# Shift products that read the condition column 128 times: an adaLN product of a hybrid encoder layer on 8 cores

## The chip, the cores and the metric

The kernel runs on the 8 cores of one Trainium2 chip, one program with a slice of the sequence for each core. There are no collectives: every core works on its own. The metric is the device time of the slowest core in microseconds (us).

## What is computed

One layer of an encoder trunk over 1024 tokens of width 1024, all in float32. A conditioning vector c makes six vectors (shift, scale and gate for two sub-layers), and the first sub-layer's input is normalised, scaled and shifted with them before one wide projection. What matters here:

```python
cond = jax.nn.silu(c)                       # (1, 1024)
mod = cond @ ada_w[l] + ada_b[l]            # (1, 6 * 1024)
sh1, sc1, g1, sh2, sc2, g2 = jnp.split(mod, 6, axis=-1)
h = modulate(rms_norm(x, norm_mix_g[l]), sh1, sc1)   # h * (1 + sc1) + sh1
proj = h @ w_in0
...
x = x + g1[:, None, :] * mix
h = modulate(rms_norm(x, norm_ffn_g[l]), sh2, sc2)
x = x + g2[:, None, :] * conv_ffn(h, ...)
```

Between the projection and the feed-forward part lie sliding-window attention and an RWKV-7 recurrence in chunks.

## The kernel before, in words

Each core computes 128 tokens of output and, since the recurrence needs the tokens before, projects the keys and values of 1024 positions. Channels lie on partitions, tokens along the free axis. Every engine has its own stream of instructions, and semaphores order them by hand; nothing is planned by a scheduler.

The start, which the change touches:

- **SyncE** (lines 250 to 283) issues all loads on one queue: `vec` (small vectors, the condition among them), the four quarters of the input `X`, the first two weight tiles `wraw`, and then for t = 0 to 7 in turn a tile of `adat` (128 rows of the scale part of `ada_w`, turned; line 260) and a tile of `adas` (the shift part, 128 output channels; line 272). Both have four buffers. The tile of `adas` for t waits until product t - 4 is done (`ada_mm`), that of `adat` until VectorE has used the one four before (`ada_used`). The other tiles of `adat` and the other weights follow.
- **ScalarE** makes `ccol = silu(c)`, a tile of 128 x 8 (line 332), one column per 128 channels. It splits weights into an fp32r high part (`whi`, line 344), and for each t it writes the modulated input twice: rounded to fp32r in `HI` (line 356) and in full in `X` (line 357).
- **TensorE** first spreads the condition over all partitions: ones times a diagonal of `ccol`, 8 matmuls of 128 columns (line 1117), and then sums squares (line 1121). Then come the **shift products**: `shift_mm(t)` (line 1126) multiplies the eight 128 x 128 blocks of `adas` for t with the eight columns of `ccol` and accumulates in one column of bank 6 or 7. It waits for its tile and for the coefficient of two products before (`coef`), which frees the bank. In the trace each of its 8 fp32 matmuls is two records with a weight load each, so a product has 16. `pre_block(n, k)` (line 1133) is an **input block**: for tile k of the modulated input 6 fp32r matmuls of 512 columns for an output tile n (high times high, high times low, low times high). The loop at line 1145 issues products 0 to 3, then, from k = 0 on, the blocks of k for n = 0 and 1, with one more product ahead of each of the next blocks until all eight are done. A block waits for `h_lo`. After that come the output tiles n = 2 to 8 with eight blocks each (line 1155), each waiting for `wlo_made`, and the **own tiles** (line 1196): fp32 matmuls of 130 to 256 columns.
- **VectorE** runs in one order (line 677): adaLN row t + 2 (`ada`, line 644: a row product of `adat` with the spread condition, which gives 128 channels of the scale), normalise X of t + 1 (line 651), the coefficients of t + 1 (lines 656 and 659; the second reads column 0 of the product's bank and adds the bias), and the fp32r **remainder** of t (`LO`, line 669), which gives `h_lo`. Then follow five adaLN rows for each of the first output tiles (line 687).
- **GpSimd** makes the low part of each weight (`wlo`, line 1036) once its high part is there.

The change stands in one line of `shift_mm`, which the loop at line 1145 calls.

Of the kernel before, what the change touches and what calls it, by code (L numbers as in the profile page):

```python
# [23 lines left out]
P = 128  # L24
D = 1024
S = 1024
KT = D // P
# [71 lines left out]
def build(nc, xF, xown, adaw0, adaw, vecs, consts, wpre, wown, loraw, wout, wffn, out):  # L99
    with ExitStack() as ctx:  # L100
        sems = {}

        def sem(name):
            if name not in sems:
                sems[name] = ctx.enter_context(nc.semaphore(name))
            return sems[name]

        def need(eng, name, count):

            if count > 0:  # L110
                eng.wait_ge(sem(name), count)
# [8 lines left out]
        def row(start, end, limit, *parts):  # L120

            made, o = [], start
            for name, shape, *dt in parts:
                made.append(at(name, o, shape, *dt))
                words = 1
                for n in shape[1:]:
                    words *= n
                o += -(-words // 8) / 32.0
            assert o <= limit, (parts[0][0], o, limit)
            return made  # L130


        vec, omu, mod, modA, omka, ccol, sbias = row(0, 0, 4, ("vec", [P, V_N]), ("omu", [P, NPRE + 1 + NJ]),
            ("mod", [P, NADA]), ("modA", [P, 2 * KT]), ("omka", [P, 1]), ("ccol", [P, KT]), ("sbias", [P, KT]))
# [10 lines left out]
        sqt, rstd, sqa, adas = row(156, 0, 192, ("sqt", [P, 2, S]), ("rstd", [P, S]), ("sqa", [P, S]), ("adas", [P, 4, D]))  # L145
# [56 lines left out]
        ps = ctx.enter_context(nc.psum_tensor("ps", [P, 8, HALF], F32))  # L202
# [905 lines left out]
        def _(pe):  # L1108
            def mm(dst, lhsT, rhs, start=True, stop=True):
                return pe.matmul(dst, lhsT, rhs, start=start, stop=stop, skip_group_check=True)  # L1110
# [5 lines left out]
            for k in range(KT):  # L1116
                last = mm(ps[:, k // 4, k % 4 * P:(k % 4 + 1) * P], ones, junk[:, k * P:(k + 1) * P], start=(k % 4 == 0))
            last.then_inc(sem("cond"), 1)
            pe.wait_ge(sem("sq_sum"), KT - 1)
            for hf in range(2):  # L1120
                last = mm(ps[:, 4 + hf, :], ones, sqa[:, hf * HALF:(hf + 1) * HALF])
# [4 lines left out]
            def shift_mm(t):  # L1126
                pe.wait_ge(sem(f"adas_in{t % 4}"), 16 * (t // 4 + 1))
                need(pe, "coef", t - 1)
                for k in range(KT):
                    last = mm(ps[:, 6 + t % 2, 0:1], adas[:, t % 4, k * P:(k + 1) * P], ccol[:, k:k + 1], start=(k == 0), stop=(k == KT - 1))  # L1130
                last.then_inc(sem("ada_mm"), 1)

            def pre_block(n, k):
# [11 lines left out]
            for t in range(KT + AHEAD):  # L1145
                if t < KT:
                    shift_mm(t)
                if t >= AHEAD:
                    pe.wait_ge(sem("wlo_made"), 2)
                    pe.wait_ge(sem("h_lo"), t - AHEAD + 1)  # L1150
                    for n in range(2):
                        pre_block(n, t - AHEAD)
# [66 lines left out]
            for hf in range(2):  # L1219
                last = mm(ps[:, 4 + hf, :], blk, asq[:, hf * HALF:(hf + 1) * HALF])  # L1220
            last.then_inc(sem("qn_mm"), 1)
            pe.wait_ge(sem("lora_ev"), 4)
            for e in range(QCH):
                last = pe.transpose(ps[:, V_BANK, e * P:(e + 1) * P], av[:, e * CH:e * CH + P], ident)
# [314 lines left out]
            for c in range(NCH):  # L1539
# [4 lines left out]
                if c == 0:  # L1544
                    pe.wait_ge(sem("wd"), NU * NCP)
                    pe.wait_ge(sem("g2c"), 1)
                    for i in range(KT):
                        last = mm(ps[:, 4 + i // 4, i % 4 * P:(i % 4 + 1) * P], g2c[:, i, :], ident, start=(i % 4 == 0))
# [16 lines left out]
            for i in range(KT):  # L1565
                last = pe.transpose(ps[:, 4 + i // 4, i % 4 * P:(i % 4 + 1) * P], x1[:, i, HALO:], ident)
# [138 lines left out]
```

## Time and profile before

| | us |
|---|---|
| median of 3 runs | 656.57 |
| lowest and highest run | 655.34, 656.68 |
| the profiled execution, span of the slowest core (4) | 654.1 |
| spans of the eight cores | 651.7 to 654.1 |
| TensorE busy, matmuls | 610.0 (93%) |
| VectorE, ScalarE, GpSimd busy | 436.8, 327.0, 195.4 |

The profile records one execution. Its own time is told as the span from the first to the last instruction of each core; the runs' times are some 2.5 us longer than the longest span. Times in rows count from the start of the span. PE is TensorE's matmuls, PEld its weight loads, DVE VectorE, ACT ScalarE, POOL GpSimd and SP SyncE, whose queue is SPq. All matmuls of the helper have line 1110, so they are told apart by their tiles: `ps<-ccol,adas` are the shift products, `ps<-HI,whi`, `ps<-LO,whi` and `ps<-HI,wlo` the input blocks, `ps<-X,wring` the own tiles. PEclk is TensorE's granted clock as a share of 2.4 GHz; before its first change in a trace it is printed as 1.00.

### The profile page before, as it was taken

To read this page: it belongs to the slowest core of one execution; us is meant where nothing else is said; L and a number is where in the kernel's file an instruction comes from. 1 tells how busy PE (TensorE), PEld (TensorE's weight loads), DVE (VectorE), ACT (ScalarE), POOL (GpSimd) and SP (SyncE) were. 2 spreads that over 40 slices of the span, in tenths; PEclk is the share of its full clock that TensorE was granted. 3 is DMA by queue.
4 is the path that set the end of the run, shared out by engine and by line. 5 is a ranking of instruction groups with operands and counts; after the bars stand their busy time and mean duration, and the time that the engine had idled before them with its cause. 6 is when DMAs were issued, how large, how long until landed. Compare 5 with 4: busy or idle time off the path is not lost.

```text
span 654.1 us, 10781 instructions; the slowest of 8 cores (651.7 to 654.1 us)
## 1 busy us (share of the span) xinstructions
PE 610.0 (93%) x4055; PEld 522.0 (80%) x4055; DVE 436.8 (67%) x874; ACT 327.0 (50%) x603; POOL 195.4 (30%) x155
## 2 busy tenths in 40 slices
PE   0699999999878999999999999999998899999997
PEld 0598888889747788877878788887887799999995
DVE  2897777744688767866687667674652437777775
ACT  4565111113748676685748667664631453333331
POOL 0300213110237252534335133533000054334441
PEclk9869999999967999999999999999999988888887
DMA  8995698954100010000100010000205399999300
GB/s 238 345 337 160 193 292 300 275 182 156 51 0 1 10 66 1 2 9 1 66 2 1 1 65 2 2 1 2 98 1 193 122 315 341 334 346 348 126 1 32
DMA packets 16546, 82.02 MB, mean 125 GB/s; under 512 B 1648, under 2 KB 2416, under 8 KB 13680
## 3 DMA queue, kind: packets, MB, share of 16 engines
q1 hardware_dynamic: 16496, 81.34, 37.8%
q8 instruction: 33, 0.54, 0.3%
q14 instruction: 17, 0.14, 0.1%
HBM read 80.81 MB, written 0.52 MB: 124 GB/s over the span
## 4 chain that ended last, share of the span: by engine, by line
PE 86%; DVE 5%; ACT 3%; DMA 3%; issue 1%; SPq 1%; DVEq 0%; ACTq 0%
PE ps L1110 82%; DMA adas<-adaw 3%; PE ps L1192 2%; PE ps L1382 1%; DVE sh L838 1%; SPq L254 0%; ACT L557 0%; PE ps L1253 0%; DVE sm L800 0%; SPq L260 0%; DVE sm L806 0%; DVE sb_s L793 0%; ACT XR L467 0%; DVE pe__109 L817 0%; SPq L272 0%
## 5 line engine op out<-in xcount | busy, mean ns | idle before, releaser
L1110 PEld LDWEIGHTS ps<-h,slot 128*128 128x128 f32 x704 | 96.1, 218 | 3.5 <-issue 1.7
L1110 PE MATMUL ps<-h,slot 128*128 128x130 f32 x704 | 96.5, 304 | 1.5 <-DVE h L992 1.5
L1104 POOL TENSOR_TENSOR dlo<-slot,dhi 128x1024 fp32r<-128x1024 f32 x22 | 52.0, 2364 | 133.4 <-ACT dhi L597 133.4
L467 ACT ACTIVATE XR<-ps 128x512 fp32r<-128x512 f32 x144 | 78.9, 597 | 11.2 <-PE ps L1110 9.3
L644 DVE SCALAR_TENSOR_TENSOR junk<-adat,cond 128x1024 f32<-128x1024 f32 x40 | 60.9, 1522 | 18.0 <-DMA adat<-adaw 16.2
L876 DVE TENSOR_TENSOR Pm<-ps,con 128x256 fp32r<-128x256 f32 x80 | 33.6, 422 | 39.1 <-PE ps L1110 38.2
L838 DVE SCALAR_TENSOR_TENSOR sh<-sh,pend,ps 64x64 f32<-64x64 f32 x128 | 35.6, 278 | 35.1 <-PE ps L1110 32.9
L1083 POOL TENSOR_TENSOR Tr<-Tr,con 128x256 fp32r<-128x256 f32 x32 | 23.2, 726 | 114.7 <-DVE Tr L888 114.7
L1110 PE MATMUL ps<-XR,Pm 128*128 128x256 f32 (+1 forms) x320 | 55.7, 297 | 0.0
L1036 POOL TENSOR_TENSOR wlo<-wraw,whi 128x1024 fp32r<-128x1024 f32 x9 | 23.8, 2651 | 99.9 <-ACT whi L344 99.9
L602 ACT ACTIVATE gu<-ps,vec 128x128 f32<-128x128 f32 x44 | 17.8, 454 | 57.8 <-PE ps L1110 57.8
L1110 PE MATMUL ps<-HI,whi 128*128 128x512 f32 x144 | 45.8, 400 | 0.0
L1110 PEld LDWEIGHTS ps<-XR,Pm 128*128 128x128 f32 x320 | 44.2, 196 | 1.6 <-issue 1.6
L1110 PE MATMUL ps<-LO,whi 128*128 128x512 f32 x144 | 45.2, 396 | 0.0
L1110 PE MATMUL ps<-HI,wlo 128*128 128x512 f32 x144 | 45.2, 396 | 0.0
L1110 PE MATMUL ps<-Pm,XR 128*128 128x128 f32 x256 | 43.0, 292 | 1.5 <-DVE Pm L876 1.5
L1020 DVE TENSOR_TENSOR alo<-gu,ahi 128x128 fp32r<-128x128 f32 x22 | 43.3, 1969 | 0.8
L1110 PEld LDWEIGHTS ps<-Pm,XR 128*128 128x128 f32 x256 | 35.3, 200 | 7.1 <-issue 4.8
L457 ACT ACTIVATE vu<-ps 64x128 f32<-64x128 f32 x64 | 17.5, 273 | 40.5 <-PE ps L1110 40.0
L1110 PE MATMUL ps<-kb,ar 64*128 64x256 f32 x128 | 35.5, 400 | 1.9 <-DVE sb_s L793 1.0
L1008 DVE SCALAR_TENSOR_TENSOR gu<-ps,vec,gu 128x128 f32<-128x128 f32 x44 | 15.2, 346 | 32.1 <-ACT gu L602 32.1
L845 DVE CAST XR<-ps 128x512 fp32r<-128x512 f32 x48 | 32.8, 684 | 2.7 <-PE ps L1110 1.5
(237 smaller groups left out, 1350.8 us busy)
## 6 DMA issues: line engine op xcount, KB each, us to landing
slot<-wffn SPq DMA_DIRECT2D x22, 1536.0 KB, 20.6
adat<-adaw SPq DMA_DIRECT2D x40, 512.0 KB, 7.6
wring<-wown SPq DMA_DIRECT2D x5, 1024.0 KB, 6.7
wraw<-wpre SPq DMA_DIRECT2D x9, 512.0 KB, 6.4
X<-xF SPq DMA_DIRECT2D x4, 1024.0 KB, 12.5
adas<-adaw SPq DMA_DIRECT2D x8, 512.0 KB, 14.9
wo<-wout SPq DMA_DIRECT2D x4, 1024.0 KB, 5.9
con<-consts SPq DMA_DIRECT2D x1, 736.0 KB, 10.9
```

The lines of the kernel that those rows point to most:

```text
L457: act.activation(vu[ip % 2][HALVES[1], c, :], ps[HALVES[1], 6, 0:P], ACT.Copy).then_inc(sem("u"), 1)
L467: act.activation(XR[:, 4 * g + 2 * b:4 * g + 2 * b + 2, :, :].rearrange("p a b c -> p (a b c)"), ps[:, 2 * g + b, :], ACT.Copy).then_inc(s ...
L602: act.activation(gu[:, 2 * (f % 2) + p, :], ps[:, f % 4, p * TOK + HALO:(p + 1) * TOK], ACT.Identity, bias=vec[:, c + 3:c + 4], scale=vec[ ...
L644: dve.scalar_tensor_tensor(out=junk[:, :], in0=adat[:, n % 4, :], scalar=1.0, in1=cond[:, :], op0=ALU.mult, op1=ALU.mult, accum_out=mod[:, ...
L838: dve.scalar_tensor_tensor(out=sh[d, c + 1, d], in0=sh[d, c, d], scalar=pend[ip % 3][d, c:c + 1], in1=ps[d, 6, 2 * P + d.start:2 * P + d.s ...
L845: dve.tensor_copy(XR[:, 4 * g + 2:4 * g + 4, :, :].rearrange("p a b c -> p (a b c)"), ps[:, 2 * g + 1, :]).then_inc(sem("xr_b"), 1)
L876: dve.tensor_tensor(firsts(Pm[lev][:, G4[g], :], lev), firsts(quad(4 + g), lev), firsts(bc(cm(C_LEV + lev), 4), lev), ALU.mult).then_inc(s ...
L1020: dve.tensor_tensor(alo[:, f % 3, :], gu[:, 2 * (f % 2), :], ahi[:, f % 3, :].bitcast(F32), ALU.subtract).then_inc(sem("act_made"), 1)
L1036: pool.tensor_tensor(wlo[n % 3][:, :], wraw[n % 3][:, :], whi[n % 3][:, :].bitcast(F32), ALU.subtract).then_inc(sem("wlo_made"), 1)
L1083: pool.tensor_tensor(Tr[par][:, qs, :], Tr[par][:, qs, :].bitcast(F32), bc(ident, 2), ALU.add).then_inc(sem("t0"), 1)
L1104: pool.tensor_tensor(dlo[:, f % 4, :], slots[f % RING][:, 2 * D:], dhi[:, f % 4, :].bitcast(F32), ALU.subtract).then_inc(sem("dlo"), 1)
L1110: return pe.matmul(dst, lhsT, rhs, start=start, stop=stop, skip_group_check=True)
```

## The change

The moving operand of the shift products becomes the same column of `ccol` read 128 times by a step of zero along the free axis, and the output becomes 128 equal columns of the bank. Nothing else is touched: the same waits, weights, order and readers.

```diff
@@ -1127,7 +1127,7 @@
                 pe.wait_ge(sem(f"adas_in{t % 4}"), 16 * (t // 4 + 1))
                 need(pe, "coef", t - 1)
                 for k in range(KT):
-                    last = mm(ps[:, 6 + t % 2, 0:1], adas[:, t % 4, k * P:(k + 1) * P], ccol[:, k:k + 1], start=(k == 0), stop=(k == KT - 1))
+                    last = mm(ps[:, 6 + t % 2, 0:P], adas[:, t % 4, k * P:(k + 1) * P], ccol[:, k:k + 1].to_broadcast([P, P]), start=(k == 0), stop=(k == KT - 1))
                 last.then_inc(sem("ada_mm"), 1)
```

## Rows read from the trace of the kernel before

**Rows 1.** The page: its first line, and the chain that ended last, by line.

```profile
span 654.1 us, 10781 instructions; the slowest of 8 cores (651.7 to 654.1 us)
...
PE ps L1110 82%; DMA adas<-adaw 3%; PE ps L1192 2%; PE ps L1382 1%; DVE sh L838 1%; SPq L254 0%; ACT L557 0%; PE ps L1253 0%; DVE sm L800 0%; SPq L260 0%; DVE sm L806 0%; DVE sb_s L793 0%; ACT XR L467 0%; DVE pe__109 L817 0%; SPq L272 0%
```

**Rows 2.** Timeline of core 4, TensorE: start, us, line, tiles, count, idle time before.

```profile
18.49 3.44 PE L1110 MATMUL ps<-junk,con 128*128 128x128 f32 x16 [18.49 <-DVE junk L637]
23.67 1.98 PE L1110 MATMUL ps<-sqa,con 128*128 128x512 f32 x4 [1.74 <-DVE sqa L625]
...
29.44 10.59 PE L1110 MATMUL ps<-ccol,adas 128*128 128x1 f32 x48 [1.15 <-DMA adas<-adaw]
39.89 1.20 PE L1110 MATMUL ps<-HI,whi 128*128 128x512 f32 x2
...
45.15 1.94 PE L1110 MATMUL ps<-ccol,adas 128*128 128x1 f32 x16
46.95 0.71 PE L1110 MATMUL ps<-HI,whi 128*128 128x512 f32 x2
...
49.80 1.84 PE L1110 MATMUL ps<-ccol,adas 128*128 128x1 f32 x16
51.50 0.72 PE L1110 MATMUL ps<-HI,whi 128*128 128x512 f32 x2
```

**Rows 3.** Windows of core 4: length, busy (count) PE, PEld, DVE, ACT, POOL; clock; DMA.

```profile
28.00:29.40 1.40, 0.29 (x3) 0.20 (x2) 1.30 (x1) 0.00 (x0) 1.40 (x1) 0.60 1.03 339
...
37.00:39.00 2.00, 2.00 (x11) 2.00 (x11) 1.97 (x8) 0.36 (x2) 0.00 (x0) 0.50 1.00 336
...
46.00:47.00 1.00, 1.00 (x11) 1.00 (x10) 0.30 (x2) 0.00 (x0) 0.00 (x0) 1.00 1.04 391
```

**Rows 4.** Window of core 2, the same columns.

```profile
26.00:39.50 13.50, 13.50 (x65) 13.48 (x64) 13.31 (x24) 8.16 (x8) 3.23 (x1) 0.50 0.98 336
```

**Rows 5.** Timeline of core 3, TensorE.

```profile
23.62 3.78 PE L1110 MATMUL ps<-sqa,con 128*128 128x512 f32 x4 [1.29 <-DVE sqa L625]
...
126.10 0.74 PE L1110 MATMUL ps<-HI,whi 128*128 128x512 f32 x2 [0.43 <-POOL wlo L1036]
```

**Rows 6.** Timeline of core 4, TensorE, two own tiles of 132 columns.

```profile
168.72 3.77 PE L1110 MATMUL ps<-X,wring 128*128 128x132 f32 x32
```

**Rows 7.** Timeline of core 4, SyncE's queue: the issue of the weights of product 3.

```profile
16.45 1.30 SPq L272 DMA_DIRECT2D adas<-adaw  x1
```

**Rows 8.** The tile adas on core 4: its eight transfers from issue to landing.

```profile
DMA to landing us min/median/max: 8.2/14.9/20.0
```

**Rows 9.** Timeline of core 4, VectorE.

```profile
34.41 0.15 DVE L659 TENSOR_TENSOR mod<-ps,vec 128x1 f32<-128x1 f32 x1
...
34.87 1.23 DVE L669 TENSOR_TENSOR LO<-X,HI 128x1024 fp32r<-128x1024 f32 x1
36.01 1.22 DVE L644 SCALAR_TENSOR_TENSOR junk<-adat,cond 128x1024 f32<-128x1024 f32 x1
...
38.76 1.22 DVE L669 TENSOR_TENSOR LO<-X,HI 128x1024 fp32r<-128x1024 f32 x1
...
61.16 1.23 DVE L669 TENSOR_TENSOR LO<-X,HI 128x1024 fp32r<-128x1024 f32 x1
...
63.76 1.23 DVE L669 TENSOR_TENSOR LO<-X,HI 128x1024 fp32r<-128x1024 f32 x1
```

**Rows 10.** Window of core 4 up to the own tiles, columns as in rows 3.

```profile
60.00:147.80 87.80, 87.80 (x391) 72.82 (x392) 61.53 (x79) 17.96 (x17) 18.17 (x7) 1.00 0.75 234
```

**Rows 11.** Spans and mean granted clock of the cores.

```profile
core 3: 653.0 us, clock 0.943
```

**Rows 12.** Timeline of core 3, VectorE: the first and the last remainder.

```profile
35.27 1.22 DVE L669 TENSOR_TENSOR LO<-X,HI 128x1024 fp32r<-128x1024 f32 x1
...
63.21 1.23 DVE L669 TENSOR_TENSOR LO<-X,HI 128x1024 fp32r<-128x1024 f32 x1
```

**Rows 13.** The chain of core 3 between 100 and 148 us, by line.

```profile
by line: PE ps L1110 45.9%; DMA adat<-adaw 28.6%; DVE junk L644 15.9%; DMA wraw<-wpre 14.5%; POOL wlo L1036 5.0%; ACT whi L344 2.2%; issue 0.7%; SPq L260 0.7%; DVEq L643 0.0%
```

## The prediction

> **What bounds the kernel now.** I read the page first: line 1110, the helper through which the matmuls go, holds 82% of the chain that ended last, so TensorE bounds nearly everything [rows 1]. Then TensorE's timeline of the slowest core, core 4, over the first 65 us, where the shift products lie. One product is 8 matmuls, 16 records. Products 1 to 3 start at 29.44 and end as the first input block starts, at 39.89: 3.48 us each. That block takes until 45.15, so 5.26. From there a round is one product (49.80 to 51.50, so 1.70) and one block (46.95 to 49.80, so 2.85), and nothing idles [rows 2]. The windows say why the first part is twice as slow as the second: the granted clock is 0.50 of full, so 1.2 GHz, while TensorE is busy for 2.00 of 2.00 us, and 1.00, so 2.4 GHz, from 46 us on, behind a block of 512-column matmuls [rows 3].
>
> Core 2 shows what one-column products do: there they run from 26.0 to 39.5 without a pause, 13.50 us busy of 13.50, at 0.50 throughout [rows 4]. There are 128-column fp32 matmuls at the start too, the 16 records that spread the condition (line 1117). On core 4 they take 3.44 us, 215 ns each, and the next four records, of 512 columns, take 1.98 us, where on core 3 the same four take 3.78: on core 4 the clock had risen behind 3 us of 128-column products, on core 3 it rose later [rows 2, 5]. Their operand is a diagonal, nearly all zeros, so what the columns hold is no bar.
>
> **The change, part by part.** No instruction is added or removed: 64 matmuls (8 products of 8) stream 128 columns in place of 1 into a bank that nothing else uses then, and VectorE still reads column 0.
>
> *A product at 2.4 GHz.* With one column it is 1.70 us, 106 ns a record, set by the weight loads and not by streaming [rows 2]. No row has 128 columns read by a step of zero. The nearest are the own tiles, 132 columns and fresh weights for each matmul: 32 records, two products' worth, in 3.77 us [rows 6]. Half of that is 1.89 with the tail of the last matmul in it. Less a tail of some 0.27 it is 109 ns a record, and scaled to 128 columns 106: the stream hides behind the weight load that follows. Bounds: 0 to +0.19 us a product. I take +0.05, since among products that follow work without a pause the tail is covered. For the five behind which the path runs (3 to 7) that is 0.25, at most 0.95. A gain is excluded, as all weight loads stay.
>
> By the Trainium skill (TensorE: Matmul & The Clock Gate, "Back-to-back issue gap") a matmul of up to 64 columns costs about 60 cycles and one of 128 costs 134; as an estimate, 74 cycles for each of 16 records are 0.5 us a product and 2.5 us for five, and the sum below would be 2.3 us smaller. The own tiles speak against it.
>
> *At 1.2 GHz.* 215 ns a record with 128 columns (line 1117) against 3.48 / 16 = 218 with one [rows 2]: nothing.
>
> *The clock.* Product 0 and those after it now stream densely. Either the level stays at 2.4 GHz, or it falls in a wait for a transfer and rises again during products 1 and 2, which at the lower level would run back to back as those of line 1117 did.
>
> *What then decides product 3.* Its weights: the transfer was issued at 16.45, and the slowest landing of these eight is 20.0 us, so 36.45 [rows 7, 8]. The DMA engines are full [rows 3], so it won't come sooner than now. The coefficient that frees product 3's bank is made at 34.56 [rows 9]. So product 3 starts at 36.45 at the latest, about when it does now (29.44 + 2 x 3.48 = 36.40), and what is won lies behind it: 36.45 + 1.70 + 2.85 = 41.00 for the start of product 4 in place of 45.15, so 4.15 us. Bounds: if the transfer lands sooner, the coefficient at 34.56 gives 6.0; if the level rises only as the first block starts, 2.4 (5.26 less 2.85).
>
> *Behind it.* Rounds of 4.55 as now. VectorE must follow: from one fp32r remainder to the next it takes 3.89 us (34.87 to 38.76), so five rounds with an adaLN row each, then one without (less 1.22), then 2.60 as now (61.16 to 63.76): the last remainder ends at 36.10 + 24.7 = 60.8 in place of 64.99 [rows 9]. TensorE wants it for its eighth block, at 41.00 + 3 x 4.55 + 1.70 + 3 x 2.85 = 64.9: 4 us to spare. If that cover went, each later remainder would hold up a block.
>
> *Sum.* 4.15 - 0.25 = 3.9 us on core 4, carried to the end: TensorE is busy for all of the 87.8 us up to 147.8 [rows 10], and what follows waits for semaphores, not for a fixed time. Core 4 goes from 654.1 to 650.2. Core 3 is at 653.0 [rows 11]. There TensorE already waits 0.43 us at 126.10 for the low part of a weight [rows 5], which comes behind VectorE's adaLN rows, and these start with the last remainder: at 36.49 + 24.7 = 61.2 in place of 64.44, so 3.2 us sooner and no more [rows 12]. Core 3 ends at 649.8, and core 4 stays last. The profiled execution has no time but its span, 654.1; the median of the runs, 656.57, lies 2.5 above. I take the 3.9 from the median: **652.7**.
>
> **The rivals.**
>
> *The level falls between products and returns late.* For: it fell at about 28.3 [rows 3], behind product 0 and in the wait for product 1's weights, and the next transfers may make TensorE wait as long again. If product 3 then runs at 3.48 and only the block is quicker, 2.4 - 0.25 gives 654.4; a rise during product 3 gives about 653.5.
>
> *The stream of weights swallows it.* Core 3's chain between 100 and 148 us is for over half transfers, adaLN rows and a split, not TensorE [rows 13]. If these come only half of 3.2 us sooner, core 3 ends at 651.4 and is last: 653.9; if not at all, at 653.0: 655.5.
>
> *Nothing happens to the clock.* Equal columns, or products with waits between, might not raise it. Against: the zeros of line 1117. The block stays at 5.26: 656.6. The Trainium skill (TensorE: Matmul & The Clock Gate, "What's actually happening") says that the gate is set by how busy TensorE has lately been. Read as occupancy, core 2's one-column products are as busy as can be, and more columns could change nothing; the 0.50 in their row disagrees with that reading.
>
> *Slower: the stream does not hide.* A read by a step of zero may come on top of the weight load. Place: products 3 to 7. Price: 16 x 106 ns = 1.70 us each, 8.5 in all, less 4.15: +4.35, 660.9. It decides from 4.15 / 5 = 0.83 us a product on, 52 ns a record. Against: the own tiles' 109 ns; for: none of them has a step of zero.
>
> **How the numbers follow.** Forecast 0.58, with a range of its own of 650.4 to 654.0; late return 0.13; weight stream 0.12; nothing 0.10; slower 0.07. A measurement of this kernel can tell about 0.2%, 1.3 us, from no change. Faster by more (below 655.3): 0.58 + 0.13 + 0.10 of the stream's case = 0.81; within: 0.10 + 0.02 = 0.12; slower 0.07. The range, below: 4.8 us won on the slowest core (a transfer 0.65 sooner, columns free) and 1.3 for the spread of the runs shown: 650.5, taken as 650.4. Above: the late return with the columns at their upper bound (2.4 - 0.95 = 1.45) gives 655.1, the stream's worst 655.5; taken as 655.9. Left out are nothing (0.10) and slower (0.07).
>
> **What would show it.** In the changed profile: granted clock 1.00 from 38 us on at the latest, not from 46; the first input block at 2.7 to 2.9 us and not 5.26; products 4 to 7 at 1.7 to 1.8; product 4 at about 41 on core 4; the first own tile near 144 where it was at 147.8; from there to the end the same time. Products over 2.5 us at clock 1.00 would prove the slower rival; 0.50 up to 45 us the empty one; longer waits for low parts the stream's. I am wrong if product 4 starts before 40 or after 43, or if what is won by 147 us is not there at the end.

## The result and the profile after

The changed kernel took 651.88 us (median of six runs, 651.23 to 652.44), the kernel before 656.55 us in the same session: a ratio of 0.9932, with a 95% interval of 0.9908 to 0.9956. Executions in which the cores of one die ran slower than the rest are left out of every ratio and every pair of times below.

The page of the changed kernel: its first line and the chain that ended last, by line; then the spans of three cores.

```profile
span 650.7 us, 10781 instructions; the slowest of 8 cores (646.4 to 650.7 us)
...
PE ps L1110 68%; DMA adat<-adaw 8%; DVE junk L644 4%; PE ps L1192 2%; DVE X L651 1%; PE ps L1382 1%; DMA wraw<-wpre 1%; DVE sh L838 1%; SPq L264 0%; ACT L557 0%; POOL wlo L1036 0%; SPq L254 0%; PE ps L1253 0%; DVE sm L800 0%; DVE sm L806 0%
```

```profile
core 3: 646.4 us, clock 0.953
core 4: 646.8 us, clock 0.954
...
core 6: 650.7 us, clock 0.949
```

The slowest core is now core 6. Core 4, the slowest before, is 7.3 us shorter and core 3 6.6 us [rows 1, 11], of which only a part is the change's, as the span of one core differs from one execution to the next (630.0 to 634.1 us for core 0 in five executions of the first experiment below); where core 4's other part comes from is told at the end of this section. Line 1110 has 68% of the chain in place of 82% [rows 1], and transfers of `adat` and VectorE's adaLN rows (line 644) hold 12%; below it is seen where.

TensorE's timeline of core 4, which answers to [rows 2]:

```profile
23.22 3.78 PE L1110 MATMUL ps<-sqa,con 128*128 128x512 f32 x4 [1.29 <-DVE sqa L625]
26.80 4.19 PE L1110 MATMUL ps<-ccol,adas 128*128 128x128 f32 x32
32.34 2.05 PE L1110 MATMUL ps<-ccol,adas 128*128 128x128 f32 x16 [1.35 <-DMA adas<-adaw]
35.55 2.05 PE L1110 MATMUL ps<-ccol,adas 128*128 128x128 f32 x16 [1.16 <-DMA adas<-adaw]
37.36 0.70 PE L1110 MATMUL ps<-HI,whi 128*128 128x512 f32 x2
...
40.21 1.94 PE L1110 MATMUL ps<-ccol,adas 128*128 128x128 f32 x16
41.91 0.71 PE L1110 MATMUL ps<-HI,whi 128*128 128x512 f32 x2
...
44.76 1.95 PE L1110 MATMUL ps<-ccol,adas 128*128 128x128 f32 x16
```

Read three things here. Products 2 and 3 (products 0 and 1 are the row of 32 records) no longer follow without a pause: TensorE waits 1.35 and 1.16 us for their weights, and each is over in 2.05 us with the tail of its last matmul. The first input block takes from 37.36 to 40.21, so 2.85 us in place of 5.26. And product 4 holds TensorE for 1.70 us (40.21 to 41.91), to the hundredth what the one-column product held it; the 1.94 of the record has the tail of the last matmul in it. Product 4 starts 4.94 us sooner on core 4, and 3.86 to 5.23 us sooner over the eight cores, 4.67 in the mean. Not all of this is the change's: SyncE issued product 3's weights at 15.81 on core 4 where the kernel before had 16.45, and over the eight cores 0.30 us sooner in the mean, before any shift product ran.

Windows of core 4, as in [rows 3] and [rows 10] (length, busy time and count of PE, PEld, DVE, ACT and POOL, granted clock, DMA share, GB/s); then that of core 2 in the stretch of [rows 4], with one of its products:

```profile
37.00:39.00 2.00, 2.00 (x13) 1.74 (x12) 1.97 (x8) 0.36 (x2) 0.00 (x0) 1.00 0.98 346
60.00:142.70 82.70, 82.70 (x366) 68.50 (x365) 62.39 (x73) 14.96 (x15) 17.17 (x7) 1.00 0.79 255
```

```profile
26.00:39.50 13.50, 10.20 (x74) 9.16 (x73) 13.31 (x23) 7.50 (x7) 3.65 (x2) 1.00 1.00 335
```

```profile
28.80 2.05 PE L1110 MATMUL ps<-ccol,adas 128*128 128x128 f32 x16 [1.30 <-DMA adas<-adaw]
```

Core 2 is the plainest pair of rows in this study. Before, TensorE was busy for 13.50 of 13.50 us at a granted clock of 0.50. Now it is busy for only 10.20 of them and the clock is 1.00 throughout, and it gets 74 matmul records done where it had done 65.

A printed 1.00 alone proves little this early, since a trace prints it until the clock's first change: on core 4 the four records at 23.22 still take 3.78 us, nearly twice the 1.98 of [rows 2], under a printed 1.00. So the durations decide. A product in 2.05 us and a first block in 2.85 are those of the upper level, and on core 4 the level rose during products 0 and 1, whose 32 records take 4.19.

The last remainder of VectorE on core 4, in place of the one that started at 63.76 [rows 9]:

```profile
59.70 1.23 DVE L669 TENSOR_TENSOR LO<-X,HI 128x1024 fp32r<-128x1024 f32 x1
```

What became of the gain between the products and the own tiles is seen from a difference: from the start of product 4 to the first own tile it is 102.53 us on cores 1, 3, 4 and 7 (core 4: 40.21 to 142.74). On core 5 it is 0.43 longer, on core 2 1.18, on core 0 1.64 and on core 6 2.62. Core 6, TensorE, with the waits, then its first own tile; the total of these waits from the view of waits; and its chain from 65 to 146 us, to be held against [rows 13]:

```profile
88.02 0.73 PE L1110 MATMUL ps<-HI,whi 128*128 128x512 f32 x2 [0.67 <-POOL wlo L1036]
...
110.40 0.73 PE L1110 MATMUL ps<-HI,whi 128*128 128x512 f32 x2 [0.32 <-POOL wlo L1036]
...
122.32 0.73 PE L1110 MATMUL ps<-HI,whi 128*128 128x512 f32 x2 [0.75 <-POOL wlo L1036]
...
144.21 5.99 PE L1110 MATMUL ps<-X,wring 128*128 128x256 f32 x27
```

```profile
PE ps L1110 <- POOL wlo L1036: 1.7, 3, 0.7
```

```profile
by line: DMA adat<-adaw 36.5%; PE ps L1110 29.4%; DVE junk L644 19.5%; DMA wraw<-wpre 8.5%; POOL wlo L1036 2.9%; SPq L264 1.6%; ACT whi L344 1.3%; issue 0.7%; SPq L260 0.4%; DVEq L643 0.1%
```

Core 6 won 4.54 us up to product 4 and gave 2.62 back to the stream of weights: 1.7 in three named waits for a low part, the other 0.9 around the same three waits, where the matmuls before and behind the gap take 0.97, 0.61 and 1.04 us more than elsewhere, waits included. Over the eight cores the latest first own tile moved from 147.99 to 144.21, 3.78 us.

That is only a part of why core 6 is last. Core 0 has its first own tile as late, at 144.11, and ends 1.9 us sooner. From the first own tile to its end core 6 takes 506.5 us, core 0 504.7 and core 4 504.1. The granted clock differs there; cores 4 and 6 between 180 and 240 us:

```profile
180.00:240.00 60.00, 54.62 (x357) 43.56 (x356) 45.07 (x96) 41.77 (x79) 30.83 (x30) 0.90 0.06 21
```

```profile
180.00:240.00 60.00, 54.99 (x329) 44.24 (x328) 45.38 (x96) 40.39 (x80) 27.16 (x27) 0.84 0.06 21
```

In the kernel before, this last part took 504.8 to 506.3 us over the cores. It was longest on core 4 (506.3, clock 0.86 in the same window), which for that reason ended last. So 2.2 of the 7.3 us by which core 4 is shorter lie behind the first own tile.

### The profile page after: what moved, and what is told of

It reads as the page before. It is cut to its first block, busy times and chain, and to the rows that moved or that the text cites. A ratio compares the mean times of both kernels' runs of the same rounds, so it can differ in the third digit from the quotient of the medians.

```text
span 650.7 us, 10781 instructions; the slowest of 8 cores (646.4 to 650.7 us)
## 1 busy us (share of the span) xinstructions
PE 605.4 (93%) x4055; PEld 517.0 (79%) x4055; DVE 440.7 (68%) x874; ACT 327.0 (50%) x603; POOL 195.5 (30%) x155
## 4 chain that ended last, share of the span: by engine, by line
PE 71%; DVE 11%; DMA 9%; ACT 4%; issue 3%; SPq 1%; POOL 0%; DVEq 0%; ACTq 0%
PE ps L1110 68%; DMA adat<-adaw 8%; DVE junk L644 4%; PE ps L1192 2%; DVE X L651 1%; PE ps L1382 1%; DMA wraw<-wpre 1%; DVE sh L838 1%; SPq L264 0%; ACT L557 0%; POOL wlo L1036 0%; SPq L254 0%; PE ps L1253 0%; DVE sm L800 0%; DVE sm L806 0%
## 5 line engine op out<-in xcount | busy, mean ns | idle before, releaser
L644 DVE SCALAR_TENSOR_TENSOR junk<-adat,cond 128x1024 f32<-128x1024 f32 x40 | 62.9, 1573 | 15.9 <-DMA adat<-adaw 13.8
L1110 PE MATMUL ps<-kb,ar 64*128 64x256 f32 x128 | 37.3, 416 | 1.9 <-DVE sb_s L793 1.0
L344 ACT ACTIVATE whi<-wraw 128x1024 fp32r<-128x1024 f32 x9 | 9.4, 1056 | 53.0 <-DMA wraw<-wpre 53.0
```

What stands on the lines that cost most here:

```text
L644: dve.scalar_tensor_tensor(out=junk[:, :], in0=adat[:, n % 4, :], scalar=1.0, in1=cond[:, :], op0=ALU.mult, op1=ALU.mult, accum_out=mod[:, ...
```

## The experiments

The theory: 128 columns keep the clock at its upper level or bring it there during products 0 to 3, their streaming hides behind the weight loads, and what is won is limited first by the transfer of product 3's weights and later by the stream of weights. The rivals: the gain comes from products 4 to 7; the step of zero or the contents matter; any 128-column work of TensorE would do.

In these runs the granted clock of the feed-forward stage was 1.00 where it was 0.81 in the result (the last section has the rows), so all times are some 17 us shorter, and each is held against the kernel before on its own chip, at about 638.5 to 638.9 us.

**Products 0 to 3 alone.**

```diff
+                    wide = P if t < 4 else 1
-                    last = mm(ps[:, 6 + t % 2, 0:P], adas[:, t % 4, k * P:(k + 1) * P], ccol[:, k:k + 1].to_broadcast([P, P]), ...
+                    last = mm(ps[:, 6 + t % 2, 0:wide], adas[:, t % 4, k * P:(k + 1) * P], ccol[:, k:k + 1].to_broadcast([P, wide]), ...
```

> Products 0 to 3 read 128 columns, products 4 to 7 one. If the gain is the clock between 28 and 45 us: all of it is here, 0.993 of the kernel before (about 652), granted clock 1.00 from 38 us on, first input block 2.85 us, products 4 to 7 at 1.70 as before. If each wide product brings a part of its own, half the gain: about 654.

Measured: 635.22 to 636.48 us, ratio 0.9956 (0.9942 to 0.9970). Core 4, TensorE, and the window from 30 to 38 us:

```profile
34.78 2.05 PE L1110 MATMUL ps<-ccol,adas 128*128 128x128 f32 x16 [0.93 <-DMA adas<-adaw]
36.59 0.71 PE L1110 MATMUL ps<-HI,whi 128*128 128x512 f32 x2
...
39.43 1.84 PE L1110 MATMUL ps<-ccol,adas 128*128 128x1 f32 x16
41.13 0.72 PE L1110 MATMUL ps<-HI,whi 128*128 128x512 f32 x2
```

```profile
30.00:38.00 8.00, 5.76 (x43) 5.20 (x42) 7.94 (x17) 4.75 (x4) 0.00 (x0) 1.00 0.99 326
```

Product 4 starts at 39.4 to 40.3 on every core, as in the changed kernel, and the interval just takes in the changed kernel's ratio on such a chip (0.9942, below). Its last core, core 5, lost 3.0 us to the stream of weights behind product 4. With one column product 4 again holds TensorE for 1.70 us (39.43 to 41.13). So the whole gain at product 4 comes from products 0 to 3.

**Products 4 to 7 alone.** The same edit with `wide = P if t >= 4 else 1`.

> Products 4 to 7 read 128 columns, products 0 to 3 one. If the gain is the clock between 28 and 45 us: nothing is left, 0.999 to 1.001 of the kernel before, clock 0.50 until the first block of 5.26 us ends. If each wide product brings a part of its own: about 654.

Measured: 637.1 to 639.7 us, ratio 0.9996 (0.9984 to 1.0007). The same views of core 4:

```profile
29.46 10.40 PE L1110 MATMUL ps<-ccol,adas 128*128 128x1 f32 x48 [1.79 <-DMA adas<-adaw]
39.72 1.20 PE L1110 MATMUL ps<-HI,whi 128*128 128x512 f32 x2
...
44.07 1.95 PE L1110 MATMUL ps<-ccol,adas 128*128 128x128 f32 x16
```

```profile
30.00:38.00 8.00, 8.00 (x39) 8.00 (x39) 7.94 (x16) 4.74 (x4) 0.00 (x0) 0.50 0.99 334
```

Nothing is won, and nothing is lost: that four products now stream 128 columns costs nothing that the interval shows. The two windows side by side are the core of the case: busy for 8.00 of 8.00 us at 0.50, and for 5.76 at 1.00. Here too the durations bear the 1.00 out: the first block takes 2.84 us in the one run (36.59 to 39.43) and 4.35 in the other (39.72 to 44.07).

**128 real columns.** ScalarE writes each condition column 128 times into a tile `ccw`, and the products read it with a step of one.

```diff
+            act.activation(ccw[:, :, :], vec[:, V_COND:V_COND + KT].unsqueeze(2).to_broadcast([P, KT, P]), ACT.Silu).then_inc(sem("cond"), 1)
...
+                    last = mm(ps[:, 6 + t % 2, 0:P], adas[:, t % 4, k * P:(k + 1) * P], ccw[:, k, :], ...
```

> 128 columns that lie in memory side by side (ScalarE writes them once, in its idle time at 4 us) in place of one column read by a step of zero. If the step of zero costs nothing: within 0.2% of the changed kernel, 0.993 of the kernel before, products at 1.70 us. If it costs on the read: products are shorter than in the changed kernel, and the time is by up to 0.5 us better.

Measured: 633.51 to 639.03 us, ratio 0.9958 (0.9941 to 0.9976). Core 4, product 4 and the block behind it:

```profile
40.28 1.95 PE L1111 MATMUL ps<-ccw,adas 128*128 128x128 f32 x16
41.98 0.71 PE L1111 MATMUL ps<-HI,whi 128*128 128x512 f32 x2
```

1.70 us again. The step of zero neither costs nor brings anything against real columns. The slowest execution, 639.03, is the profiled one; its core 4 lost 5.0 us behind product 4, where it waited 2.6 us for low parts and the granted clock was 0.50 from 126 to 127 us, behind the longest of these waits.

**256 columns.** The price of the stream once it no longer hides: `0:2 * P` and `.to_broadcast([P, 2 * P])`.

> 256 columns in place of 128. If the stream hides behind the weight loads only up to their length: 16 records of 213 ns, a product of 3.4 us at clock 1.00, 1.7 more for each of products 3 to 7, and 8.5 us more than the changed kernel, about 660. If streaming is not what takes the time: the same as the changed kernel, 652.

Measured: 644.70 to 645.07 us, ratio 1.0098 (1.0081 to 1.0115). Core 4:

```profile
25.60 14.16 PE L1110 MATMUL ps<-ccol,adas 128*128 128x256 f32 x64 [0.20 <-DMA adas<-adaw]
...
42.34 3.64 PE L1110 MATMUL ps<-ccol,adas 128*128 128x256 f32 x16
...
48.55 1.68 PE L1110 MATMUL ps<-ccol,adas 128*128 128x256 f32 x7
```

A round takes 48.55 - 42.34 = 6.21 us in place of 4.55, so 1.66 more for one product. The first four products follow each other without a pause, and product 4 starts at 43.13 in the mean of the cores, where the run with products 0 to 3 wide has 39.91. 3.2 and four rounds of 1.66 make 9.8; the time is 9.0 us above that run's (medians 644.92 against 635.91). This is the prediction's slower rival made real: its price is right, and it needs twice the columns. That it is the weight load behind which 128 columns hide is argued from this; no run changes the weight loads.

**Fillers in place of wide products.** One-column products as before, and behind each of products 0 to 2 eight 128-column matmuls that nobody reads.

```diff
-                    last = mm(ps[:, 6 + t % 2, 0:P], ..., ccol[:, k:k + 1].to_broadcast([P, P]), ...
+                    last = mm(ps[:, 6 + t % 2, 0:1], ..., ccol[:, k:k + 1], ...
+                if t < 3:
+                    for _ in range(KT):
+                        mm(ps[:, 3, 0:P], ones, ident)
```

> Products with one column as before; behind each of products 0 to 2 stand 8 matmuls of 128 columns on constants into a bank that is not in use, their results read by nobody. If the clock answers to dense matmuls of any kind: clock 1.00 from 38 us on at the latest, first block 2.85 us, product 4 near 41, and 652 to 653.5. If only something in the shift products themselves counts: clock 0.50 to 45 us and 656 to 658.

Measured: 645.65 to 647.83 us, ratio 1.0130 (1.0099 to 1.0161). Slower, which I had not expected. The traced execution took 648.34 us and is not in the ratio; in each of the three that are, too, two or three cores end at 641.0 to 646.0 us and the others at 630.8 to 639.1. Core 4, TensorE, then core 3, with a window of core 3 (`ps<-con` are the fillers):

```profile
31.39 2.03 PE L1110 MATMUL ps<-con 128*128 128x128 f32 x16
...
41.39 1.84 PE L1110 MATMUL ps<-ccol,adas 128*128 128x1 f32 x16
```

```profile
37.11 3.41 PE L1110 MATMUL ps<-ccol,adas 128*128 128x1 f32 x16
40.39 3.76 PE L1110 MATMUL ps<-con 128*128 128x128 f32 x16
...
52.48 1.95 PE L1110 MATMUL ps<-ccol,adas 128*128 128x1 f32 x16
```

```profile
38.00:47.00 9.00, 9.00 (x43) 9.00 (x44) 4.70 (x10) 2.37 (x2) 0.00 (x0) 0.50 0.78 249
```

Five cores ran products and fillers at the upper level (1.87 us for the eight fillers behind a product on core 4, 31.39 to 33.26) and started product 4 at 41.4 to 43.6. On cores 1 and 3 the level fell at 28 to 29 us. On core 5 the durations show it low from 24.44 on, though its trace prints 1.00. At the lower level eight fillers took 3.55 us (40.39 to 43.94 on core 3), the level stayed low until 52 to 57 us, and product 4 started at 52.2 to 57.0. The slowest core sets the time. So 128-column work in between can go with the upper level, but mixed half and half with one-column products it did not hold or bring it on every core, and where it fails it is a load of its own. Wide products add no instruction.

**A column of zeros.** The products read a column of zeros 128 times, made by GpSimd. Left out: the shift of the first sub-layer.

```diff
+            pool.memset(zero[:, :], 0.0)
...
+                    last = mm(ps[:, 6 + t % 2, 0:P], adas[:, t % 4, k * P:(k + 1) * P], zero[:, 0:1].to_broadcast([P, P]), ...
```

> The changed kernel with a column of zeros as the moving operand, so the shift of the first sub-layer is left out. If the clock answers to columns whatever they hold: as the changed kernel, 0.993 of the kernel before, clock 1.00 by 38 us. If it answers to what they hold: clock 0.50 to 45 us, 656.5.

Measured: 634.07 to 636.59 us, ratio 0.9949 (0.9930 to 0.9969). The window of core 4:

```profile
30.00:38.00 8.00, 5.57 (x47) 5.17 (x45) 7.94 (x16) 4.75 (x4) 0.00 (x0) 1.00 1.00 339
```

The clock is 1.00 as in the changed kernel, products 2 and 3 take 2.02 and 2.05 us there, and product 4 starts at 39.7 to 41.0 on the eight cores. What the columns hold has no part in it.

**Weights ahead of adaLN rows.** From here on the question is what limits the gain. In SyncE's loop the load of the next weight tile goes ahead of the five tiles of `adat`.

```diff
             for i in range(NPRE):
+                if i + 3 < NPRE:
+                    load_pre(i + 3)
                 for n in range(KT + ADAS * i, min(KT + ADAS * (i + 1), NADA - KT)):
                     load_ada(n)
-                if i + 3 < NPRE:
-                    load_pre(i + 3)
```

> The changed kernel with each weight tile's load issued ahead of its five adaLN tiles on the queue and not behind them. If the stream of weights has taken back a part on four cores (TensorE's waits of 0.7 to 1.7 us for low parts there): those waits are gone, 78.5 us or less from the third output tile to the own tiles on all cores, and 1 to 2 us less than the changed kernel, about 650.3. If the stream takes nothing back: as the changed kernel, 651.9.

Measured: 633.20 to 634.59 us, ratio 0.9937 (0.9917 to 0.9956). Core 6 over the stretch in which it lost 2.62 us in the changed kernel, first in the changed kernel and then here:

```profile
65.40:144.20 78.80, 77.06 (x337) 62.83 (x336) 57.64 (x68) 13.55 (x14) 14.36 (x6) 1.00 0.78 258
```

```profile
65.20:144.00 78.80, 78.80 (x350) 65.36 (x349) 58.57 (x69) 16.41 (x16) 16.86 (x8) 1.00 0.76 259
```

TensorE is busy for all of it, no core waits for a low part, and from product 4 to the first own tile it is 102.53 or 102.54 us on all eight. So what the four cores lost came from the order of the loads: the five traces with the first products 128 wide and the old order all have such waits, on one to four cores, and the four with weights first have none. For the time, this was run again beside the changed kernel.

> The changed kernel itself, on the chip of the three runs beside it, since the runs with the first products wide gave 0.995 to 0.996 of the kernel before on other chips and the first measurement 0.993. If the gain is the same everywhere: 0.993 to 0.996, and the slowest core has waits of TensorE for low parts of weights, 0.7 to 2.6 us in all, which some other cores do not have.

> The changed kernel with each weight tile's load ahead of its five adaLN tiles, on the same chip as the changed kernel. If the stream of weights takes back a part of the gain on the slowest core: 1 to 2 us less than the changed kernel, none of the waits for low parts left. If it does not set the slowest core: the same within 0.5 us.

Measured: the changed kernel 634.00 to 636.45 us, ratio 0.9942 (0.9920 to 0.9963); with weights first 634.47 to 634.88, ratio 0.9931 (0.9914 to 0.9947). There were again no waits with weights first, and in the changed kernel only one, of 0.5 us on core 1, which was not its last core: what the stream costs changes from execution to execution. Some 0.7 us lie between the two ratios, and the intervals overlap. The waits are gone with weights first; a gain in time is not shown.

**The same order with one-column products.** The kernel before with weights first.

> The kernel before with the loads in that same order, one column as before. If the stream of weights only became a bound because TensorE comes to it 4 us sooner: nothing, 0.999 to 1.001. If it bounded the kernel before as well: 1 to 2 us less, 0.997.

Measured: one run, 640.38 us, not below the kernel before beside it (638.54 to 639.96), and no interval. No gain by the order alone is to be seen, but by time this is inconclusive.

**Block 0 ahead of product 3.** Weights first, and `AHEAD = 2` in place of 3, so that the first block need not wait for product 3's weights.

> As the run before, and the first input block goes ahead of product 3 and no longer behind it. TensorE then starts it at the first remainder's end, near 36.1, and not at 37.4, and has 1.0 to 1.3 us less ahead of the third output tile: about 649.2. If product 3's later end makes VectorE late: no gain over the run before.

Measured: 635.36 to 637.42 us, ratio 0.9967 (0.9954 to 0.9980): about 2 us worse than weights first alone, against my expectation. Core 5, TensorE, and a window:

```profile
32.44 2.02 PE L1110 MATMUL ps<-ccol,adas 128*128 128x128 f32 x16 [1.43 <-DVE mod L659]
36.46 0.70 PE L1110 MATMUL ps<-HI,whi 128*128 128x512 f32 x2 [1.99 <-DVE LO L669]
...
40.72 2.09 PE L1110 MATMUL ps<-ccol,adas 128*128 128x128 f32 x16
```

```profile
37.70:41.00 3.30, 3.30 (x10) 2.58 (x9) 3.27 (x7) 2.12 (x2) 0.00 (x0) 0.50 1.00 336
```

Now the first block waits 1.99 us for VectorE's remainder; it starts at 36.5 in the mean of the cores, where it started at 37.2 with weights first, and product 3's 1.70 us, which had lain in that wait, come behind it. And on cores 1 and 5 of the profiled execution, on core 5 behind 1.43 and 1.99 us of waiting, the level fell within the first block, on core 5 from 37.7 to 41.0, to 0.50. On core 6 it fell sooner, behind 2.04 us of waiting: there product 2 took 3.31 us (33.31 to 36.62). So products of 128 columns do not hold the level through every wait; this is the prediction's rival of a late return, on three of eight cores.

**Product 3's weights sooner.** Weights first, and the issue of `adas` for t = 3 ahead of that of `adat` for t = 3.

```diff
-                load_ada(t)
+                if t != 3:
+                    load_ada(t)
                 ...
+                if t == 3:
+                    load_ada(t)
```

> Weights first, and the weights of product 3 issued ahead of the adaLN tile beside them, so that they land about 1.3 us sooner. If product 3's transfer is what its start waits for, as the prediction has it: product 3 starts at VectorE's coefficient, near 34.6, the first block near 36.4 in place of 37.3, and 0.7 to 1.0 us less than with weights first alone. If VectorE's first remainder, near 36.1, or its row waits: no gain, or a loss up to 0.5.

Measured: two runs, 633.25 and 634.07 us, and no interval. The trace shows the place. Core 4 with weights first, then with this swap:

```profile
35.37 2.05 PE L1110 MATMUL ps<-ccol,adas 128*128 128x128 f32 x16 [0.86 <-DMA adas<-adaw]
37.18 0.71 PE L1110 MATMUL ps<-HI,whi 128*128 128x512 f32 x2
```

```profile
35.15 2.02 PE L1113 MATMUL ps<-ccol,adas 128*128 128x128 f32 x16 [0.46 <-DVE mod L662]
36.92 0.71 PE L1113 MATMUL ps<-HI,whi 128*128 128x512 f32 x2
```

What ends product 3's wait is no longer the transfer but VectorE's coefficient. So the transfer was the limit, as the prediction had it, and behind it the coefficient stands close: the first block starts at 36.6 in the mean of cores 4 to 7 in place of 37.2, some 0.7 us sooner. Whether that reaches the end is not settled.

## Why the prediction was right, and where it was not

**The bound and the mechanism** held. The first stretch ran at the lower level because of one-column products, and with 128 columns it stays at the upper or rises to it during products 0 and 1: 0.50 became 1.00 on core 2 for all of its 13.5 us, with zeros as with the condition, and with real columns as with a step of zero. That the waits of over a microsecond would not bring it down was not sure beforehand: with waits of up to 2 us, in the run with block 0 ahead of product 3, it fell on three cores. The prediction let the Trainium skill (TensorE: Matmul & The Clock Gate, "What's actually happening") stand for the rival that nothing happens, read as occupancy. The traces disagree with that reading: TensorE at 8.00 of 8.00 us busy was granted 0.50, and at 5.57 of 8.00 it was granted 1.00.

**The price of the columns** was mis-sized: 0.05 us for each of products 3 to 7 and 0.25 in all were taken, and for products 4 to 7 it is 0.00. Product 4 holds TensorE for 1.70 us with one column, with 128 by a step of zero and with 128 real ones. Product 3, which starts behind a wait, takes 1.81 (35.55 to 37.36) where the sum had 1.70; whether the 0.11 comes from the columns or from the wait, no run separates. The term came from an own tile and a guessed tail; the bound of 0 was the right end. By the Trainium skill (TensorE: Matmul & The Clock Gate, "Back-to-back issue gap") the estimate had been 0.5 us a product; in products 4 to 7 no part of that is seen.

**What decides product 3** was named rightly, its transfer, and the issue ahead of it confirms it. Its landing was given as 36.45 at the latest, from the slowest of eight transfers. Product 3 in fact starts at 35.55 on core 4, 0.9 sooner. This is the term that was too small: 4.94 us won at product 4 on core 4, not 4.15, between the two bounds of 2.4 and 6.0. But 0.64 of the 0.9 is the earlier issue, 15.81 for 16.45, which the change cannot have caused; from issue to start it is 19.7 us, and 20.0 was taken. Product 4 started at 40.21 on core 4, just inside the 40 to 43 of the prediction's own sign, and before 40 on five other cores.

**Behind product 4** the rounds of 4.55 us hold (40.21 to 44.76), and VectorE follows: its last remainder ends at 60.93, predicted 60.8. The first own tile of core 4 came at 142.74, predicted near 144. The prediction's last sign, the same time from there to the end, failed on core 4: 506.3 us became 504.1, with the granted clock between 180 and 240 us at 0.90 in place of 0.86. The prediction had put this stretch at no change, and it moved by more than half of what was forecast.

**Which core ends last** was wrong. The prediction had the stream of weights limit core 3 and leave core 4 last. In the profiled execution neither waited at all; cores 0, 2, 5 and 6 lost 0.43 to 2.62 us between product 4 and the own tiles (on core 5, with 0.43, no row names a wait), and core 6 came last, by this loss and by 2.4 us more than core 4 behind the first own tile. In another execution only core 1 waited 0.5 us by the view of waits. The stream does take some of the gain, as its rival said, but which core it takes it from changes with the execution, and one wait of 0.43 us on one core in one trace was too little to name the core.

**The sum.** 652.7 was forecast from 3.9 us won, and the measured median is 651.88, 4.67 below the kernel before. That the mean core also won 4.67 at product 4 is a coincidence, since the time follows the core that ends last. Two errors stand against each other in the sum: at product 4 the mean core won 0.8 more than the sum had, and the core that ends last gave some of that back to the stream of weights, which the sum had not charged. The sum was worked out for core 4, which was last in the kernel before by what came behind its own tiles. So the mechanism was right, and luck had a part in how near the number came. The two profiled executions differ by 3.4 us in their spans (654.1 and 650.7) and by 3.78 in their latest first own tile, less than the medians; the interval of the ratio reaches from 2.9 to 6.0 us and holds all of these.

## What to carry to other kernels

Where small matmuls with fresh weights run at half the granted clock although TensorE never idles, widen their moving operand by a step of zero, as far as a product gets no longer by it: 128 columns cost nothing here, 256 cost 1.66 us a product. Widen the work that is there rather than adding filler, which has to be run at the low level wherever it fails to keep the high one. Then look for what the faster stage now waits for, a transfer 1.2 us late and a stream of weights here, and name it as a range over cores, not as the core that one trace shows: which core ends last can hang on a stretch that the change does not touch.

## What the runs showed of the hardware that was not expected

The granted clock of TensorE did not follow how long TensorE is busy: 128x1 matmuls without a pause stayed at 0.50, which is 1.2 GHz (8.00 of 8.00 us busy), and 128x128 ones with over a microsecond of waiting between some of them stayed at 1.00, 2.4 GHz (5.57 of 8.00, a product in 2.05 us).

The same program was granted two clocks in the same stage. Core 4 between 540 and 600 us, in the feed-forward stage, first the changed kernel in the result, then measured again:

```profile
540.00:600.00 60.00, 60.00 (x393) 57.34 (x393) 43.97 (x72) 21.23 (x41) 24.43 (x11) 0.81 1.00 343
```

```profile
540.00:600.00 60.00, 60.00 (x461) 56.71 (x460) 51.71 (x85) 24.78 (x48) 28.55 (x13) 1.00 1.00 345
```

393 matmul records against 461 in the same 60 us, at 0.81 and 1.00. It is some 17 us of the whole and has nothing to do with the change: the ratio was 0.9932 in the one and 0.9942 in the other. Whether it goes by chip is not shown. The runs on chips 1, 7 and 13 had 1.00 here, but in one of the six executions of the result core 4 ended at 629.3 us with a mean clock of 0.989, beside six cores of 646.9 to 650.2 at 0.950 to 0.954.
